# A two-layer decoder trunk in split fp32: a reordered opening, and the low halves of the joints all on VectorE

## What was changed

1. Opening: h before its shift is kept in the PSUM bank `stat`, not in `mod`. VectorE makes block 0 whole before it turns to the scale and shift of block 1, and takes the shift of block k+1 after the low half of block k. ScalarE splits units 1 and 2 earlier. TensorE starts after two kept blocks of x; the order of the first products and the zeros differ (32 zeros before, 20 after). The store of x for later goes out after the loads of unit 5 and the first four `ada` tiles, not after unit 7.
2. Joints: VectorE makes all eight low halves of the first half of the tokens (three were GpSimd's, each with an extra ScalarE pass over `mod`). ScalarE splits unit U+2 after block 0 of h, and U+3 after block 7 (they were after blocks 4 and 6); at the two joints after a mixer U+2 stays later, after block 4. There VectorE makes the low half of U+1 one block earlier. In the second half of the tokens TensorE takes the last two blocks unit by unit.
3. Change to pairs: `mod` is filled by GpSimd as h_hi + h_lo, not by ScalarE adding the shift.

```diff
 # sync: the store of x in the first FFN
-                    sp.wait_ge(src_ready, Q_IN[n] + KT * (half + 1 if p else 1))
+                    if p:
+                        sp.wait_ge(src_ready, Q_IN[n] + KT * (half + 1))
+                    else:
+                        sp.wait_ge(x_kept_dve, 4)
+                        sp.wait_ge(x_kept_act, 4)
...
-                        if i == 0:
-                            store_x(0)
-                            store_x(1)
+                            if i == 0 and m == 1:
+                                store_x(0)
+                                store_x(1)
 # GpSimd
-            def joint_low(n, k):
-                pool.wait_ge(joint_full, pool_lows(Q_IN[n] + k + 1))
-                pool.tensor_tensor(h_lo[:, k, tok(0)], modulated_home(Q_IN[n], k)[:, tok(0)],
-                                   h_hi[:, k, tok(0)].bitcast(F32), ALU.subtract).then_inc(pool_lo_ready, 1)
...
+            def whole(p, k):
+
+                pool.wait_ge(act_lo_ready, Q_IN[N_FFN[p]] + (2 * KT if p else k + 1))
+                pool.tensor_tensor(mod[:, k, :], h_hi[:, k, :].bitcast(F32), h_lo[:, k, :].bitcast(F32), ALU.add)\
+                    .then_inc(full_ready, 1)
 # TensorE, first_group
                     together = 3 if half else 2
-                    for k in range(KT):
-                        lows_made(pe, Q_IN[n] + 8 * half + k + 1)
+                    side_by_side = KT - 2 if half else KT
+                    for k in range(side_by_side):
+                        pe.wait_ge(act_lo_ready, Q_IN[n] + 8 * half + k + 1)
                         for s in range(together):
...
+                    for s in range(together):
+                        for k in range(side_by_side, KT):
+                            pe.wait_ge(act_lo_ready, Q_IN[n] + 8 * half + k + 1)
                             product(s, k, half)
 # TensorE, opening_group
-                pe.wait_ge(x_kept_act, 4)
-                add_zeros(3, 8, alone=True)
-                for pair in range(2):
-                    for k in range(2):
-                        for s in (2 * pair, 2 * pair + 1):
-                            product(s, k)
-                        add_zeros(2 * pair, 4)
+                pe.wait_ge(x_kept_act, 2)
+                add_zeros(1, 8, alone=True)
+                product(0, 0)
+                product(1, 0)
+                add_zeros(0, 6)
+                product(2, 0)
+                add_zeros(0, 3)
+                for s in range(3):
+                    product(s, 1)
+                for k in range(2):
+                    product(3, k)
                 for k in range(2, KT):
                     for s in range(4):
                         product(s, k)
-                    if k < 4:
-                        add_zeros(0, 4)
+                    if k == 2:
+                        add_zeros(0, 3)
 # ScalarE, split_high: the extra pass for GpSimd's blocks
-                if q in POOL_LOWS:
-                    home = modulated_home(q - k, k)[:, t]
-                    act.activation(home, home, ACT.Identity, bias=bias[:, k:k + 1]).then_inc(joint_full, 1)
 # ScalarE, norm
                     split_high(Q_IN[n] + k, k, tok(0), ada_v[:, 3 * n, :])
-                    if k in (4, 6):
-                        high_part(U + k // 2)
+                    if k == (4 if mixer else 0):
+                        high_part(U + 2)
                     if mixer and k in LATE_MIXER:
                         last_square(4 + LATE_MIXER.index(k))
+                high_part(U + 3)
 # ScalarE, fast_pairs
-                full_modulated(range(KT // 2))
...
-                full_modulated(range(KT // 2, KT))
 # ScalarE, ffn
-                    gate_of(p, f)
-                    high_part(u + 4)
+                    if f:
+                        gate_of(p, f)
+                        high_part(u + 4)
+                    else:
+                        high_part(u + 4)
+                        gate_of(p, f)
 # VectorE, opening (first_modulated now writes stat, first_low reads it)
-            first_tiles(0)
-            for k in range(KT):
+            first_scale(0)
+            first_shift(0)
+            first_modulated(0)
+            first_low(0)
+            first_scale(1)
+            first_shift(1)
+            for k in range(1, KT):
                 first_modulated(k)
                 if k + 1 < KT:
-                    first_tiles(k + 1)
+                    first_scale(k + 1)
                 first_low(k)
+                if k + 1 < KT:
+                    first_shift(k + 1)
```

More of the change, by code:

```diff
@@ L142 @@
 Q_IN = (Q_F0, Q_A, Q_F1, Q_F2, Q_B, Q_F3, Q_RESULT)
-POOL_LOWS = tuple(Q_IN[n] + k for n in range(1, SUBS) for k in (2, 4, 6))
-def pool_lows(i):
-    return sum(t < i for t in POOL_LOWS)
 HALVES = tuple(SQ_BASE[r] - KT * r for r in range(SUBS))
@@ L346, in build_trunk @@
         act_lo_ready = sem("act_lo_ready")
-        joint_full = sem("joint_full")
-        pool_lo_ready = sem("pool_lo_ready")
         g_hi_ready = sem("g_hi_ready")
@@ L445, in build_trunk @@
         pool_step = sem("pool_step")
[L447 to L452, removed]
         def read_out(eng, T, n):
@@ L694, in _ @@
                     .then_inc(shift_product, 1)
-            def joint_low(n, k):
-                pool.wait_ge(joint_full, pool_lows(Q_IN[n] + k + 1))
-                pool.tensor_tensor(h_lo[:, k, tok(0)], modulated_home(Q_IN[n], k)[:, tok(0)],
-                                   h_hi[:, k, tok(0)].bitcast(F32), ALU.subtract).then_inc(pool_lo_ready, 1)
-            for n in range(1, SUBS):
-                for k in (2, 4, 6):
-                    joint_low(n, k)
+            def whole(p, k):
+                pool.wait_ge(act_lo_ready, Q_IN[N_FFN[p]] + (2 * KT if p else k + 1))
+                pool.tensor_tensor(mod[:, k, :], h_hi[:, k, :].bitcast(F32), h_lo[:, k, :].bitcast(F32), ALU.add)\
+                    .then_inc(full_ready, 1)
+            for k in range(KT):
+                whole(0, k)
+            for p in range(1, 4):
+                for k in range(KT):
+                    whole(p, k)
         @block.tensor
@@ L747, in first_group @@
                                 take_acc(T, s)
+                            product(s, k, half)
+                    for s in range(together):
+                        for k in range(side_by_side, KT):
+                            pe.wait_ge(act_lo_ready, Q_IN[n] + 8 * half + k + 1)
                             product(s, k, half)
@@ L758, in out_product @@
             def out_product(U, T, q, s, k, early=()):
-                lows_made(pe, q + k + 1)
+                pe.wait_ge(act_lo_ready, q + k + 1)
                 if k == 0:
@@ L1269, in fast_pairs @@
                 B, W, F, c = U_FAST[p], W_FFN[p], FAST_BEFORE[p], PLAIN[p] - 4
[L1271 to L1276, removed]
                 def right_high(i):
@@ L1657, in first_split @@
                 act.wait_ge(shift_made, k + 1)
-                act.activation(h_hi[:, k, :], mod[:, k, :], ACT.Identity, bias=ada_v[:, 0, k:k + 1])\
+                act.activation(h_hi[:, k, :], stat[:, :], ACT.Identity, bias=ada_v[:, 0, k:k + 1])\
                    .then_inc(act_hi_ready, 1)
@@ L1666, in _ @@
             scale_column(0)
+            high_part(1)
             shift_column(0)
+            first_split(0)
             keep_x(6)
             keep_x(7)
-            high_part(1)
-            for k in range(KT):
+            high_part(2)
+            for k in range(1, KT):
+                scale_column(k)
+                shift_column(k)
                 first_split(k)
[L1673 to L1677, removed]
+                if k == 1:
+                    high_part(3)
             norm(1, U_A, ffn(0))
@@ L1726, in lows @@
                         if k >= homes(q):
-                            lows_made(dve, q + k - homes(q) + 1)
+                            dve.wait_ge(act_lo_ready, q + k - homes(q) + 1)
                         make(k)
-                    if k >= 1 and q + k - 1 not in POOL_LOWS:
+                    if k >= 1:
                         low(k - 1)
@@ L1748, in between @@
                     if k == 4:
+                        low_part(U + 1)
                         add(4)
@@ L1752, in between @@
                         add(5)
-                        low_part(U + 1)
                     if k == 6:
@@ L2211, in make @@
                     if t >= 2:
-                        lows_made(dve, Q_A_OUT + t - 1)
+                        dve.wait_ge(act_lo_ready, Q_A_OUT + t - 1)
                     dve.wait_ge(a_factor_ready, h + 1)
@@ L2347, in make @@
                     if t >= 2:
-                        lows_made(dve, Q_B_OUT + t - 1)
+                        dve.wait_ge(act_lo_ready, Q_B_OUT + t - 1)
                     dve.wait_ge(b_factor_ready, h + 1)
@@ L2432, in _, with first_scale, first_shift @@
             dve.wait_ge(cond_ready, 1)
-            def first_tiles(k):
+            def first_scale(k):
```

(16 more changed lines are left out.)

## The program it belongs to

```python
cond = jax.nn.silu(c)
for i in range(DEPTH):
    ada = (cond @ ada_w[i] + ada_b[i]).reshape(-1, 3, 3, D_MODEL)
    h = modulate(x, norm_g[i, 0], ada[:, 0, 0], ada[:, 0, 1])      # rmsnorm(x, g) * (1 + scale) + shift
    x = x + 0.5 * ada[:, 0, 2, None, :] * swiglu(h, ffn_w13[i, 0], ffn_w2[i, 0])
    h = modulate(x, norm_g[i, 1], ada[:, 1, 0], ada[:, 1, 1])
    y = mlstm_mixer(h, ...) if i % 2 == 0 else diff_attn_mixer(h, ...)
    x = x + ada[:, 1, 2, None, :] * y
    h = modulate(x, norm_g[i, 2], ada[:, 2, 0], ada[:, 2, 1])
    x = x + 0.5 * ada[:, 2, 2, None, :] * swiglu(h, ffn_w13[i, 1], ffn_w2[i, 1])
return rmsnorm(x, final_g)
```

## Where the time went without the edit

| what | value |
|---|---|
| time, median of 3 runs (lowest, highest) | 1906.97 us (1905.39, 1909.76) |
| profiled execution: time, span | 1905.79 us, 1903.9 us |
| TensorE matmul busy | 1867.1 us (98%) |
| VectorE, ScalarE, GpSimd busy | 1430.1, 894.9, 35.9 us |
| chain that ended last | PE 82%, DVE 9%, ACT 3%, DMA 3%, issue 2% |
| TensorE busy in 52 to 80 us | 24.72 of 28.00 us, granted clock 0.95 |
| TensorE busy at the first joint, 378 to 396 us | 17.11 of 18.00 us, granted clock 1.00 |
| TensorE busy at the second change to pairs, 632 to 658 us | 25.87 of 26.00 us |
| load of a unit of the first mixer (arena<-wa), median from issue to landing | 3.6 us |

### Profiler output for the unedited kernel

The page is one execution under the profiler, slowest core; times in us unless marked ns, Lnnn a source line. Parts: engine busy times, 40 slices in busy tenths (PEclk is TensorE's granted clock), DMA queues, the critical chain, the costliest instruction groups (busy, mean ns, idle before and its releaser), DMA issues.

```text
span 1903.9 us, 30428 instructions
## 1 busy us (share of the span) xinstructions
PE 1867.1 (98%) x11752; PEld 1678.9 (88%) x11752; DVE 1430.1 (75%) x2000; ACT 894.9 (47%) x1435; POOL 35.9 (2%) x35
## 2 busy tenths in 40 slices
PE   7999999999999999999999999999999999999997
PEld 5799998888778999998899999889877799999886
DVE  6788868686577888868678888796786778888434
ACT  6266542244344656642265565224444456566321
POOL 4000000000000000000000000000000000000000
PEclk9999999999999999999999999999999999999999
DMA  8733259624213432349733322973321233323432
GB/s 345 265 111 111 100 183 338 240 89 155 66 56 101 133 111 90 109 179 334 260 122 122 110 89 86 344 254 89 111 67 45 67 124 121 109 90 105 135 98 82
DMA packets 86002, 273.51 MB, mean 144 GB/s; under 512 B 8560, under 2 KB 18928, under 8 KB 84888
## 3 DMA queue, kind: packets, MB, share of 16 engines
q1 hardware_dynamic: 85712, 271.83, 41.6%
q10 hardware_dynamic: 200, 0.52, 0.1%
HBM read 261.82 MB, written 10.50 MB: 143 GB/s over the span
## 4 chain that ended last, share of the span: by engine, by line
PE 82%; DVE 9%; ACT 3%; DMA 3%; issue 2%; SPq 0%; DVEq 0%; ACTq 0%
PE outp L711 12%; PE outp L712 12%; PE outp L710 12%; PE acc L710 11%; PE acc L712 11%; PE acc L711 11%; PE stats L710 2%; PE stats L712 2%; PE stats L711 2%; DVE w_lo L1707 2%; DMA arena<-w 1%; PE outp L1000 1%; DMA early_ada<-ada 1%; ACT w_hi L1212 1%; ACT mod L1275 1%
## 5 line engine op out<-in xcount | busy, mean ns | idle before, releaser
L710 PE MATMUL acc<-h_hi,w_hi 128*128 128x256 f32 (+1 forms) x1220 | 397.8, 326 | 11.1 <-DVE w_lo L1707 5.5
L1212 ACT ACTIVATE w_hi<-arena 128x1024 fp32r<-128x1024 f32 (+2 forms) x231 | 209.9, 909 | 383.4 <-DMA arena<-w 192.5
L711 PE MATMUL acc<-h_lo,w_hi 128*128 128x256 f32 (+1 forms) x1220 | 389.2, 319 | 0.0
L712 PE MATMUL acc<-h_hi,w_lo 128*128 128x256 f32 (+1 forms) x1220 | 389.1, 319 | 0.0
L1914 DVE TENSOR_TENSOR w_lo<-arena,w_hi 128x1024 fp32r<-128x1024 f32 (+1 forms) x272 | 290.5, 1089 | 101.7 <-ACT w_hi L1292 97.9
L1707 DVE TENSOR_TENSOR w_lo<-arena,w_hi 128x1024 fp32r<-128x1024 f32 (+2 forms) x229 | 236.6, 1035 | 165.6 <-ACT w_hi L1212 164.2
L1292 ACT ACTIVATE w_hi<-arena 128x1024 fp32r<-128x1024 f32 (+1 forms) x272 | 257.8, 949 | 75.8 <-PE stats L712 28.6
L710 PE MATMUL outp<-g_hi,w_hi 128*128 128x512 f32 (+1 forms) x792 | 290.2, 366 | 0.0
L711 PE MATMUL outp<-g_lo,w_hi 128*128 128x512 f32 (+1 forms) x792 | 289.5, 365 | 0.0
L712 PE MATMUL outp<-g_hi,w_lo 128*128 128x512 f32 (+1 forms) x792 | 289.4, 365 | 0.0
L710 PEld LDWEIGHTS acc<-h_hi,w_hi 128*128 128x128 f32 x1220 | 232.6, 191 | 34.8 <-issue 9.8
(11 more groups left out here) (280 smaller groups left out, 3426.7 us busy)
## 6 DMA issues: line engine op xcount, KB each, us to landing
arena<-w SPq DMA_DIRECT2D x174, 512.0 KB, 3.7
ada_raw<-ada SPq DMA_DIRECT2D x64, 512.0 KB, 5.9
arena<-ada SPq DMA_DIRECT2D x56, 512.0 KB, 5.9
arena<-w SPq DMA_DIRECT2D x64, 384.0 KB, 3.6
arena<-w SPq DMA_DIRECT2D x64, 320.0 KB, 4.5
arena<-wa SPq DMA_DIRECT2D x33, 512.0 KB, 3.6
arena<-wb SPq DMA_DIRECT2D x32, 512.0 KB, 3.6
early_ada<-ada SPq DMA_DIRECT2D x8, 1024.0 KB, 17.7
```

What stands on the lines that cost most here:

```text
L710: pe.matmul(bank, a_hi, b_hi, start=start, stop=False, skip_group_check=onto)
L711: pe.matmul(bank, a_hi, b_lo, start=False, stop=False, skip_group_check=onto)
L712: return pe.matmul(bank, a_lo, b_hi, start=False, stop=stop, skip_group_check=onto)
L1212: act.activation(w_hi[base % SLOTS][:, 0:n], src[:, 0:n], ACT.Copy).then_inc(hi_ready, 1)
```

## Expected

The prediction took TensorE to bound the kernel, so that time can come only from its idle stretches and zeros. Its terms: -4.9 - 3.9 + 3.3 - 1.2 = -6.7 us, so 1900.3 us, range 1896.0 to 1904.5.

## Timing with the edit

The edit hardly moved the run time (-0.44%).

The changed kernel takes 1898.89 us (median of 7 runs, 1896.73 to 1900.27) against 1905.39 us before (7 runs): a ratio of 0.9956, 95% interval 0.9946 to 0.9966. By the two medians the gain is 6.5 us, by the ratio 8.4 us. The profiled executions took 1897.78 us (span 1895.7) and 1905.79 us (span 1903.9), 8.2 us of span apart.

What follows compares the result with a forecast made beforehand.

Steps and rivals of the forecast that it cites:

- The opening and the stretch behind it: Start of the kernel to the first joint: -4.9 us in the opening group and -3.9 us behind it.
- The opening group: First four units: with an earlier first low half and twelve fewer zeros it ends near 47 us, not 52: -4.9 us.
- TensorE would follow VectorE: In the opening group: TensorE is paced by VectorE, which still needs about 2.7 us a block.
- Behind the group: After the opening group: nearly all of TensorE's 3.3 us of weight waits and over 1 us of half-clock matmuls go, -3.9 us.
- The joints after an FFN: Three joints: the low half of U+2 starts near 392.8, not 391.68 us, TensorE waiting: +1.1 us each, +3.3.
- The stall: Joints after an FFN: ScalarE wants U+2 straight after block 0, U+2 lands at 386.5 us, block 1 waits until 387.5.
- The joints after a mixer and the mixers: After the two mixers one ScalarE stall goes: -1.2 us in all.
- The forecast's stall: After the two mixers: the ScalarE stall expected to go, -1.2 us in all.
- The changes to pairs: Change to pairs: gives nothing, since TensorE was busy for 25.87 of 26 us there.

## Review

### Why the prediction held in its sum, and where its terms were off

The forecast was -6.7 us, to 1900.3 us (1896.0 to 1904.5); measured were 1898.89 us and, between the two traces, -8.2 us. The main cause is the opening together with the early store of x. With these alone the kernel took 1897.84 us, as fast as the full change (1898.89 us), and with only the store put back to its old place it took 1906.17 us, as slow as the kernel before (1906.96 us beside it).

**The opening and the stretch behind it: -8.8 forecast, -9.47 measured** (ScalarE's first root of the norm at the first joint, 379.56 us before, 370.09 us after). The mechanism was right in the main: TensorE starts on block 0 sooner, multiplies twelve zeros fewer, and no longer waits for the load behind the store. The opening group, the first four units, ended at 46.3 us and not 51.9, so 5.6 us sooner where the forecast had 4.9. That TensorE would follow VectorE in it did not show: after block 0 each low half of h was ready 0.3 to 0.6 us before TensorE took it. Behind the group came another 3.8 us, where the forecast had 3.9, but not from nearly all of the waits: the wait of 2.3 us went, and with it about 1.6 us of slow matmuls (an estimate: eight took 3.63 us, at a granted clock of 0.54, and would take 2.06 us at the usual spacing of 0.227 us). The wait of 1.0 us behind the group stayed, as 1.1 us for ScalarE's gate.

The forecast added these two terms as if each stood by itself, and they don't. The early store alone, in the kernel before, brought -3.8 us at the first joint; the new order with the store in its old place brought -3.3. A faster opening in front of a late load gives part of its gain back: with the store late TensorE ended the opening group 5.4 us sooner, but then waited 4.1 us for the unit for which the kernel before had waited 2.3 us. Together the two were worth 9.5 us, 2.4 more than their sum, in traces that scatter by 1.3 us there.

**The joints after an FFN: +3.3 forecast, +4.8 measured** (from ScalarE's first root at a joint to its second). The stall was right in kind, the wait was another one. ScalarE wants unit U+2, the third of the next sub-layer, after block 0 of h and stands there until it has landed (idle for 2.44 us behind block 0 at the first joint, where it had been 1.02 us). The forecast had TensorE wait for the low half of that unit; it waited for the low half of block 1 of h, which stands behind the stalled ScalarE: 2.06, 2.18 and 2.58 us at the three joints. The forecast also set nothing against the stall for the rest of the change at these joints. With U+2 split after block 4, and all else as changed, TensorE waited about 0.25 us for a low half of h at each, and the joints took 14.86 us, 0.7 us under the kernel before, where TensorE waits 0.5 and 0.2 us for GpSimd's low halves: the early U+2 hid a gain. So the stall's own price is 1.8 to 2.8 us a joint, and that the first joint grew by just the forecast 1.1 us is partly luck. At the second the granted clock fell after the wait, to 0.50 for 3.2 us, and at the third the load landed later, so that ScalarE stood for 2.96 us. These are the stretches between the two roots of the three joints (start and end; length; busy us and instructions of TensorE's matmuls, its weight loads, VectorE, ScalarE and GpSimd; granted clock; DMA share; GB/s):

```profile
370.00:386.75 16.75, 14.58 (x113) 13.81 (x112) 13.33 (x23) 8.76 (x14) 0.00 (x0) 1.00 0.28 83
944.30:961.95 17.65, 15.47 (x112) 14.99 (x112) 13.55 (x23) 8.76 (x15) 0.00 (x0) 0.90 0.44 131
1297.95:1315.15 17.20, 14.50 (x112) 13.73 (x111) 13.35 (x23) 8.77 (x15) 0.00 (x0) 1.00 0.28 74
```

**The joints after a mixer and the mixers: -1.2 forecast, -6.3 measured.** The joints after a mixer became 1.9 and 2.0 us shorter, not 0.6 each. TensorE's waits account for 1.4 and 1.5 us of that. At the first of them it had waited 1.0 us for the last low half of h, behind a ScalarE that stood 1.0 us before a load, and 0.25 and 0.15 us for weights; after, it waits for nothing at either and is busy for all of the 17.59 us. The forecast's stall is among these, but which edits take the waits away was not tried alone. The forecast also passed over the new order in the second half of the tokens, in which TensorE takes the last two blocks unit by unit: with that order undone the first mixer took 0.9 us longer, and TensorE waited 0.9 us for its fifth unit.

**The changes to pairs: nothing forecast, +2.8 measured.** This step failed. It took a full TensorE (25.87 of 26 us) as proof that no change there could matter. That proves only that nothing could be won. `mod` is now filled by GpSimd, and its sums made VectorE's subtractions and sums beside them up to 2.6 times as long (0.68 to 1.78 us, 1.23 to 2.31 us). The slack in front of the pairs was smaller than that: TensorE waited 1.0 to 1.3 us at each of three changes. With ScalarE filling `mod` there, 0.4 us of these 3.3 us were left, and the three FFNs took 2.7 us less. The Trainium skill (SBUF — State Buffer, "Who interferes with whom") says that a VectorE instruction with two SBUF inputs contends with a GpSimd instruction that reads SBUF, and that one with at most one such input, outside the two-port modes, does not. The trace agrees: the product that reads PSUM kept 0.67 us.

So it is luck that the sum came near: errors of +1.5, +2.8, -5.1 and -0.7 us offset each other. Left open are 0.5 us of each joint after a mixer, 0.75 us of the first mixer and the whole of the second. What GpSimd's sums cost in the first FFN was not tried either.

### What to carry to other kernels

Two savings on one path don't add when one of them stands before a wait: ask of each what it is worth without the other. A full engine says that nothing can be won beside it, not that nothing can be lost; before work moves to GpSimd, look what VectorE does in the same microseconds and where its operands lie. An in-order engine that is asked for a loaded tile one step early stalls everything behind it, so compare the landing time of the load with the place in the order.

### What the runs showed of the hardware

At the three joints after an FFN TensorE, busy until then, waited 2.06, 2.18 and 2.58 us. Behind the shortest and the longest of these waits the granted clock stayed at 1.00. Behind the one of 2.18 us it was 0.50 from 954.2 to 957.4 us, which is 1.2 of the 2.4 GHz, and the spacing of the matmuls went from 0.12 to 0.21 us; then it was 1.00 again. So in this trace the length of the wait alone does not tell whether the clock falls. With U+2 split after block 4, and waits of about 0.25 us, all three joints ran at 1.00.

VectorE's instructions with two SBUF operands took up to 2.6 times as long beside GpSimd's sums (0.68 to 1.78 us), and the one with a PSUM operand was not slowed (0.67 us).
